# Weight splits placed between the convolution channels, and the last splits of the merge reordered

### What does this kernel compute?

```python
def hyena_branch(p, conv_w, conv_b, filt, bias):
    z = conv_b + pp[:, 0:L] * conv_w[0]           # short convolution, 3 taps
    for j in range(1, HY_SHORT):
        z = z + pp[:, j:j + L] * conv_w[j]
    x0, x1, v = jnp.split(z, 3, axis=-1)
    u = v * x1
    return x0 * (bidir_long_conv(u, filt) + u * bias)   # by a Fourier transform

def merge_branches(a, b, m, p_gate, w_pa, w_pb, w_pc, w_out):
    ga, gb, gm = jnp.split(jax.nn.sigmoid(p_gate), N_BRANCH, axis=-1)
    y = ga * (a @ w_pa) + gb * (b @ w_pb) + gm * (m @ w_pc)
    return y @ w_out
...
mod = jnp.split((silu_c @ w_mod[l] + b_mod[l])[:, None, :], N_MOD, axis=-1)   # 6 x 1024 columns
```

### Which lines change?

Three things move. In layer 0, modulation unit 10 goes from ahead of gate unit 15 to behind it, together with unit 11. In both layers, ScalarE and VectorE split output unit 16 after the sigmoids and gate products of unit 15, and no longer ahead of them. In both layers, VectorE makes the low halves of units 8 and 9 after convolution channels 3 and 5, and no longer after the product `u` of the channels; ScalarE's high halves stay where they are. No operation is added or taken away.

```diff
--- before.py
+++ after.py
@@ -83,7 +83,7 @@
 
     first = [("mod", g) for g in range(4)] + [("mix", i) for i in range(4)]
     if l == 0:
-        early, behind = [], {9: (4,), 10: (5,), 11: (6,), 12: (7,), 13: (8,), 14: (9, 10), 15: (11,)}
+        early, behind = [], {9: (4,), 10: (5,), 11: (6,), 12: (7,), 13: (8,), 14: (9,), 15: (10, 11)}
     else:
         early, behind = [("mod", g) for g in range(4, 8)], {9: (8,), 10: (9,), 12: (10,), 13: (11,)}
     rest = []
@@ -1383,7 +1383,7 @@
                             chunk += 1
                     for b in range(3):
                         group = 9 + 4 * half + b
-                        for p in range(where(l, group) + 1, where(l, group + 1) + 1):
+                        for p in range(where(l, group) + 1, where(l, group + 1) + 1 - (half and b == 2)):
                             split_at(l, p)
                         for j in range(4):
                             act.wait_ge(*after("gate_mm", l, half, b, j))
@@ -1392,7 +1392,7 @@
                                 act.wait_ge(*after("gated", l, g - 2))
                             f(sig[:, g % 2, 0:n], ps[chunk % 4][:, 0:n], ACT.Sigmoid).then_inc(*now("merge_evac", l, chunk))
                             chunk += 1
-                    for p in range(*((where(l, 12) + 1, where(l, 13) + 1) if half == 0 else (where(l, 17), where(l, 17) + 1))):
+                    for p in range(*((where(l, 12) + 1, where(l, 13) + 1) if half == 0 else (where(l, 16), where(l, 17) + 1))):
                         split_at(l, p)
 
                 base = [landed(l, NSEQ + i)[1] for i in range(RING)]
@@ -1831,10 +1831,11 @@
                     dve.wait_ge(*after("conv_done", l, c))
                     if c == 1:
                         split(l, 7)
+                    if c == 3:
+                        split(l, 8)
+                    if c == 5:
+                        split(l, 9)
                 tt(z[:, 2:4, 0:n], z[:, 2:4, 0:n], z[:, 4:6, 0:n], ALU.mult).then_inc(*now("u_ready", l))
-                split(l, 8)
-                split(l, 9)
-
                 def spectrum_product(st):
                     dve.wait_ge(*after("U_copied", l, st))
                     if st > 0:
```

### What did one profiled run look like?

One profiled execution on the slowest core, in us unless ns is written; L12 is line 12 of the kernel. 1 busy time (PEld: TensorE's weight loads), 2 busy tenths in 40 slices (PEclk: granted clock), 3 DMA queues, 4 the chain that ended last, 5 costly groups with the idle time before them and its releaser, 6 DMA issues.

```text
span 1611.2 us, 36912 instructions
## 1 busy us (share of the span) xinstructions
PE 1289.6 (80%) x15913; PEld 938.5 (58%) x15950; DVE 1115.3 (69%) x1336; ACT 962.8 (60%) x1058; POOL 29.2 (2%) x31
## 2 busy tenths in 40 slices
PE   4697799889989857999998677678899846767765
PEld 2454444544444337998988444345788726766664
DVE  6745656446648177799998476466667678999993
ACT  5726543344534264699997456654466366888882
POOL 2300000000000000000000000000000000000000
PEclk9798899999999979999999887878999977898887
DMA  9221213125445020699998344024467414999981
GB/s 368 100 79 48 74 46 114 43 105 199 166 164 203 1 82 25 230 400 422 422 422 345 159 151 183 19 97 164 177 222 286 173 53 164 421 422 423 421 364 55
DMA packets 41547, 322.68 MB, mean 200 GB/s; under 512 B 4715, under 2 KB 8108, under 8 KB 9196
## 3 DMA queue, kind: packets, MB, share of 16 engines
q1 hardware_dynamic: 40764, 319.46, 50.1%
q0 software_dynamic: 688, 1.85, 0.3%
HBM read 320.24 MB, written 1.05 MB: 199 GB/s over the span
## 4 chain that ended last, share of the span: by engine, by line
PE 45%; DVE 23%; ACT 12%; DMA 11%; issue 7%; SPq 2%; DVEq 1%; ACTq 0%
PE banks L497 43%; DVE wlo L1561 13%; DMA stage<-in_moe_w_gate 10%; ACT whi L1117 6%; DVE arena L1561 5%; ACT arena L1117 5%; PE banks L733 1%; SPq L381 1%; ACT L1117 1%; DVE arena L1565 1%; ACT h L1117 1%; PE banks L1083 1%; DVE arena L1782 1%; DVE xT L1569 1%; DMA arena<-in_sink 0%
## 5 line engine op out<-in xcount | busy, mean ns | idle before, releaser
L1561 DVE TENSOR_TENSOR wlo<-stage,whi 128x2048 bf16<-128x2048 f32 (+3 forms) x264 | 670.7, 2577 | 137.5 <-ACT whi L1117 136.6
L497 PE MATMUL banks<-arena,whi 128*128 128x64 bf16 (+4 forms) x6650 | 520.3, 219 | 121.5 <-DVE wlo L1561 96.4
L1117 ACT ACTIVATE whi<-stage 128x2048 bf16<-128x2048 f32 (+3 forms) x264 | 558.2, 2133 | 55.3 <-DMA stage<-in_moe_w_gate 19.1
L497 PEld LDWEIGHTS banks<-arena,whi 128*128 128x128 bf16 x6656 | 433.3, 103 | 165.2 <-issue 88.3
L497 PE MATMUL banks<-arena,wlo 128*128 128x64 bf16 (+4 forms) x3325 | 479.1, 219 | 1.9 <-issue 1.9
L1117 ACT ACTIVATE arena<-banks 128x512 f32<-128x512 f32 (+7 forms) x351 | 173.8, 522 | 380.0 <-PE banks L497 261.9
L497 PEld LDWEIGHTS banks<-arena,wlo 128*128 128x128 bf16 x3328 | 330.0, 103 | 19.5 <-issue 2.7
L497 PE MATMUL banks<-h,whi 128*128 128x512 bf16 (+1 forms) x1232 | 297.8, 335 | 36.7 <-DVE h L1561 28.5
L497 PE MATMUL banks<-arena 128*128 128x128 bf16 (+8 forms) x1255 | 201.4, 320 | 55.8 <-DVE arena L1561 30.3
L497 PE MATMUL banks<-h,wlo 128*128 128x512 bf16 (+1 forms) x618 | 207.1, 335 | 0.1
L497 PEld LDWEIGHTS banks<-h,whi 128*128 128x128 bf16 x1248 | 121.0, 99 | 123.6 <-issue 21.5
(11 more groups left out here) (152 smaller groups left out, 896.1 us busy)
## 6 DMA issues: line engine op xcount, KB each, us to landing
stage<-in_moe_w_gate SPq DMA_DIRECT2D x64, 1024.0 KB, 9.7
stage<-in_moe_w_up SPq DMA_DIRECT2D x64, 1024.0 KB, 9.8
stage<-in_moe_w_down SPq DMA_DIRECT2D x64, 1024.0 KB, 9.4
stage<-in_w_mod SPq DMA_DIRECT2D x24, 2048.0 KB, 9.1
stage<-in_unit_gt SPq DMA_DIRECT2D x12, 2048.0 KB, 8.2
stage<-in_unit_p SPq DMA_DIRECT2D x4, 2048.0 KB, 8.4
stage<-in_unit_out SPq DMA_DIRECT2D x4, 2048.0 KB, 8.8
stage<-in_unit_hy SPq DMA_DIRECT2D x6, 1024.0 KB, 4.7
```

What stands on the lines that cost most here:

```text
L497: return nc.tensor.matmul(o, a, b, start=start, stop=stop)
L1117: return nc.scalar.activation(o, i, func, **kw)
L1561: return nc.vector.tensor_tensor(o, a, b, op)
```

### How long did it take before?

| | before |
|---|---|
| time, median of 3 | 1613.02 us (1610.27 to 1614.78) |
| profiled execution | 1613.02 us, span 1611.2 us |
| TensorE matmul busy | 1289.6 us (80%) |
| VectorE busy | 1115.3 us (69%) |
| ScalarE busy | 962.8 us (60%) |
| chain that ended last | PE 45%; DVE 23%; ACT 12%; DMA 11% |
| of it, VectorE's low halves (L1561, `wlo`) | 13% |
| of it, ScalarE's high halves (L1117, `whi`) | 6% |

### What was expected?

It took TensorE as mostly busy where the change acts, stopped by weight splits on ScalarE and VectorE (3.6 and 4.4 us a unit). 7.1 + 1.0 - 1.5 + 2.5 = +9.1 us gave 1622 us, range 1616 to 1627.

### What happened to the run time?

Run time went up by 0.88%.

| | before | after |
|---|---|---|
| time, median | 1613.9 us (1610.27 to 1620.49, 4 runs) | 1631.56 us (1630.14 to 1633.23, 4 runs) |
| ratio | | 1.0088, interval 1.0062 to 1.0113 |
| span of the profiled execution | 1611.2 us | 1628.4 us |
| TensorE matmul busy | 1289.6 us | 1303.7 us |
| VectorE, ScalarE busy | 1115.3, 962.8 us | 1115.8, 963.0 us |

The account below looks back on a forecast made before the run.

Parts of the forecast that it names:

- Hyena, layer 1: VectorE's two splits between convolution channels make TensorE wait 7.1 us before its transposes, plus about 1.0 for lower clock.
- merge, layer 1: Output unit's split moves behind the gate matmuls, so its matmuls start at 1265.0 instead of 1262.44: +2.5 us.
- Hyena, layer 0: Matmul chunks are twice as long, so the slack just covers the two moved splits: 0.
- merge, layer 0: Output unit's matmuls start near 504.2 instead of 507.08, -2.9 us; new idle time may cost 2.7 again; taken as -1.5.
- What it held against itself: Layer 1 transposes late anyway, only 1 us of splits shows; layer 0 gains 2.9 and 2.7 us: about 1611.

### Why the prediction had the direction right and the size wrong

The prediction was 1622 us (+9), range 1616 to 1627, and slower with a chance of 0.82. The direction was right and most of the mechanism too, the size was not: 1631.56 us, ratio 1.0088 or +14 us (10 to 18).

The main cause of the slowdown: in layer 1 two groups of weight splits stand ahead of work that TensorE is waiting for, where before they ran beside its matmuls. The two edits of layer 1 alone took 1630.08 us, +16.8 us (14.0 to 19.4), the whole loss; the merge edits of layer 0 alone took 1614.70 us, +1.3 us (-1.3 to +4.0).

The forecast added up four terms. Up to the last residual addition of layer 1, where the trace of the changed kernel is 15.2 us behind, they measure as follows; the later split of the output unit in layer 1 is the largest miss:

| term | forecast, us | measured, us |
|---|---|---|
| Hyena, layer 1: wait and clock | 7.1 + 1.0 | 9.9 |
| merge, layer 1: later output split | 2.5 | 5.2 |
| Hyena, layer 0 | 0 | 0 |
| merge, layer 0 | -1.5 | 0.1 |
| sum | 9.1 | 15.2 |

- **Hyena, layer 1: the wait right, the clock too small.** It said that two low halves (8.75 us) minus the 1.7 us that TensorE still had to work would stop TensorE for 7.1 us, and that half clock behind the pause would cost 1.0 us, a figure for which it gave no working. The trace has one wait of 7.1 us at the transposes, as said (1137.71 us, from which the 1.7 were taken, is where the transposes began before, and not their end; it is up to their start that TensorE has work that needs no product, so the sum holds). The clock cost more: the granted clock was 0.50 for the first 3.7 us behind the pause, the four transposes took 1.12 us instead of 0.44 and the 40 matmuls behind them 7.87 instead of 6.09, 2.5 us in all, so that the product of spectra came 9.6 us later. The next 40 lost 1.7 us more (8.03 instead of 6.34), a later piece of 50 won 1.5 back (5.54 instead of 7.03), and at the last residual addition it was 9.9 us. With these splits alone moved, the kernel took 1623.11 us, +9.5 us (6.5 to 12.6).
- **Hyena, layer 0: right.** The slack covers the two splits where the chunks are twice as wide: the transposes moved from 276.05 to 276.49 us, the same 0.44 by which the padding ahead of them had already moved (234.70 to 235.14). VectorE was now done 0.8 us ahead of them.
- **Merge, layer 1: the step that failed.** It took the cost for the later start of the output projection alone, +2.5 us. The start did move by 2.5 us (144.7 instead of 142.1 us from the clearing of the Hyena padding in layer 1), but the projection also got longer, from 20.55 to 23.26 us, and with this edit alone the kernel took 1620.31 us, +8.4 us (5.6 to 11.1). Two things had been left out. First, TensorE had been doing seven eighths of the first output chunk while VectorE still made the later parts of y: the chain's last piece grew from 173 to 194 matmuls, 21 of them, about 2.3 us as an estimate from 21.37 us for 194 at full clock. Second, two waits of 1.54 us each became a single pause of 8.3 us, and half clock followed it: with TensorE kept busy in it the projection took 21.37 us, not 23.26, so 1.9 us, and the kernel took 1616.51 us, +4.0 us (1.9 to 6.0). Against this stands what the kernel before lost to its own half clock there (0.50 from 1262.4 to 1265.0); 2.5 + 2.3 + 1.9 minus the 5.2 measured up to the end of the projection leaves 1.5 us for that, an estimate.
- **Merge, layer 0: right up to the start, wrong on what stays.** It said that the output projection would start 2.9 us earlier and kept 1.5 of it. The start was 2.7 us earlier. At the end of the projection 0.8 us was left, because the pause ahead of it, where half clock followed (0.50 from 504 to 508 us in the changed kernel), took the place of the one that had stood ahead of the gate unit (0.50 from 480 to 485 us before). At the start of layer 1 nothing was left (0.1 us behind), and nothing shows in the time.
- **What it held against itself** was that the transposes of layer 1 might come late for another reason, so that only 1 us of the splits would show. They did not come late: all of the 7.1 us was a wait for VectorE.

The clock's part is shown for single stretches, not for the whole kernel. Where only the output split of layer 1 was moved, 14 matmuls ran in 3 us at 0.50 behind the pause of 8.3 us, and 27 at 1.00 once the pause was filled with matmuls that nobody reads. The Trainium skill, in "TensorE: Matmul & The Clock Gate", section "What's actually happening", says that the default state is throttled and that activity releases it; these windows agree. So a pause can cost more than its length. In the changed kernel with both pauses of layer 1 filled in this way, the product of spectra came 2.2 us earlier, but half clock then fell on later stretches (0.50 from 1172 to 1176, 0.72 from 1224 to 1230 us, where the changed kernel had 1.00), and the time, ratio 1.0091 (1.0060 to 1.0122), is too rough to say whether anything was gained.

Behind the projection the loss grew again, by 1.6 to 2.0 us up to the expert stage, in the three kernels that moved the output split of layer 1 and left the pause empty, and by 0.1 us at most in the others. The granted clock where the experts are chosen was 0.51 or 0.52 in those three and 0.82 in the five others, also with the pause filled. So the clock is the likely cause of this part too; it was not tested by itself. Not settled: why the changed kernel reads +14 us and its two edits of layer 1 by themselves +16.8, which the intervals allow, as they allow +8.4 in the time beside +6.8 in the trace for the output split.

### What carries over to other kernels?

An operation on an engine off the chain is free only in the place where it stands: before moving it, look at what that engine does next and who waits for it, and set the operation's length against the time that the waiting engine still has to work (here 8.75 against 1.7 us in layer 1, and enough slack in layer 0, whose chunks are twice as wide). A producer that gives its result in parts lets the consumer run ahead, and holding the consumer's other operand back loses that as well as the delay. Count the slower matmuls behind each new pause of TensorE (1.9 and 2.5 us here behind pauses of 8.3 and 7.1 us), and expect gains of 2 to 3 us at one place to be gone a stage later unless the time shows them.

### What did the runs show of the hardware?

The granted clock fell to half behind both new pauses of 7 to 8 us. Unexpected was what became of a later pause in the same code, in which TensorE is idle for 3.17 or 3.20 us in every kernel. The 50 matmuls behind it, first in the kernel before and then in the changed kernel:

```profile
1163.43 7.03 PE banks L497 x50
```

```profile
1175.16 5.54 PE banks L497 x50
```

They took 7.00 to 7.04 us in the four kernels that left the Hyena splits of layer 1 where they were, 5.53 or 5.54 us in the three that moved them, and 8.46 us in the one that moved them and filled the pause of 7.1 us ahead of the transposes. The granted clock behind the pause was 0.57, 1.00 and 0.50. So the same short pause is followed by full clock in one kernel and by half in another, and a change some 26 to 30 us ahead of it moves what it costs by up to 2.9 us. The two lower figures repeat from kernel to kernel; for 8.46 there is one kernel. Two waits of 1.54 us with three matmuls between them were followed by half clock as well: in the kernel before, it was 0.50 from 1262.4 to 1265.0 us.
